# A decoder block on eight cores: the order of the head groups, and where the halo tokens are loaded

**Profiler page.** One profiled execution on the slowest core, in us unless ns is written; L12 is line 12 of the kernel. 1 busy time (PEld: TensorE's weight loads), 2 busy tenths in 40 slices (PEclk: granted clock), 3 DMA queues, 4 the chain that ended last, 5 costly groups with the idle time before them and its releaser, 6 DMA issues.

```text
span 1055.4 us, 16792 instructions; the slowest of 8 cores (1052.7 to 1055.4 us)
## 1 busy us (share of the span) xinstructions
PE 973.6 (92%) x5626; PEld 519.9 (49%) x5626; DVE 596.6 (57%) x837; ACT 370.4 (35%) x631; POOL 50.4 (5%) x62
## 2 busy tenths in 40 slices
PE   1566699999999699999999999999999999999997
PEld 1333477857587354444445444444444444444443
DVE  4444523568867654344456634847575656666477
ACT  4354414774566642222225533020212111121343
POOL 4000011000000010000000100000000000000000
PEclk9887899999999999999999999999999999999999
DMA  9934132142041398110244090050505040410033
GB/s 241 235 102 141 41 55 47 22 77 26 1 73 16 42 190 157 14 20 1 41 78 143 2 153 7 1 80 2 80 1 79 2 69 12 50 31 1 1 160 160
DMA packets 47121, 69.95 MB, mean 66 GB/s; under 512 B 3008, under 2 KB 31808, under 8 KB 47040
## 3 DMA queue, kind: packets, MB, share of 16 engines
q0 software_dynamic: 36704, 32.18, 22.5%
q1 hardware_dynamic: 10336, 36.71, 10.7%
HBM read 92.67 MB, written 8.39 MB: 96 GB/s over the span
## 4 chain that ended last, share of the span: by engine, by line
PE 86%; issue 4%; DMA 3%; DVE 3%; ACT 3%; DVEq 0%; POOL 0%; ACTq 0%; POOLq 0%
PE psf L397 63%; PE psf L441 9%; PE psf L445 6%; DMA arena<-w_in 3%; PE psf L452 3%; PE psf L475 1%; ACT arena L719 1%; PE psf L523 1%; PE psf L517 1%; PE psf L555 1%; ACT arena L710 1%; DVE arena L944 1%; PE psf L537 1%; PE psf L587 1%; DVE arena L924 1%
## 5 line engine op out<-in xcount | busy, mean ns | idle before, releaser
L397 PE MATMUL psf<-arena 128*128 128x512 bf16 x3072 | 665.5, 379 | 0.1
L397 PEld LDWEIGHTS psf<-arena 128*128 128x128 bf16 x3072 | 299.9, 98 | 359.2 <-issue 0.3
L825 ACT ACTIVATE arena<-psf 128x512 f32<-128x512 f32 x128 | 76.4, 597 | 309.7 <-PE psf L397 309.7
L1003 DVE SCALAR_TENSOR_TENSOR arena<-psf,arena 128x512 f32<-128x512 f32 x224 | 166.8, 750 | 30.6 <-PE psf L397 11.8
L441 PE MATMUL psf<-arena 128*128 128x512 bf16 (+1 forms) x480 | 126.1, 407 | 44.8 <-DVE arena L891 41.8
L991 DVE SCALAR_TENSOR_TENSOR arena<-psf,arena 128x512 bf16<-128x512 f32 x128 | 88.5, 691 | 138.0 <-ACT arena L825 138.0
L961 DVE TENSOR_TENSOR arena<-psf,arena 128x512 f32<-128x512 f32 x64 | 44.2, 691 | 96.9 <-PE psf L397 96.9
L441 PEld LDWEIGHTS psf<-arena 128*128 128x128 bf16 x480 | 47.4, 104 | 95.7 <-issue 60.4
L799 ACT ACTIVATE arena<-psf 128x512 f32<-128x512 f32 x64 | 38.1, 597 | 123.5 <-PE psf L397 123.5
L776 ACT ACTIVATE arena<-arena 128x512 bf16<-128x512 f32 (+1 forms) x98 | 60.2, 620 | 60.3 <-DVE arena L924 33.0
L712 ACT ACTIVATE arena<-psf 128x512 bf16<-128x512 f32 (+1 forms) x65 | 37.5, 579 | 89.8 <-PE psf L441 68.0
(11 more groups left out here) (70 smaller groups left out, 525.0 us busy)
## 6 DMA issues: line engine op xcount, KB each, us to landing
arena<-xh SPq DMA_DIRECT2D x48, 512.0 KB, 8.6
arena<-w_m POOLq DMA_DIRECT2D x16, 1024.0 KB, 16.1
arena<-w_in POOLq DMA_DIRECT2D x20, 512.0 KB, 8.7
y<-arena SPq DMA_DIRECT2D x16, 512.0 KB, 2.6
arena<-w_out POOLq DMA_DIRECT2D x1, 2048.0 KB, 23.9
arena<-btab SPq DMA_DIRECT2D x3, 512.0 KB, 3.6
arena<-w_po POOLq DMA_DIRECT2D x4, 384.0 KB, 7.6
arena<-gmix_b SPq DMA_DIRECT2D x1, 512.0 KB, 8.4
```

What stands on the lines that cost most here:

```text
L397: inst = pe.matmul(o, lhsT=l, rhs=r, start=i == 0, stop=i == len(pairs) - 1)
L825: act.activation(out=rtmp[no % 2], in_=w512(ps), func=AF.Relu).then_inc(relu_done, 1)
L1003: dve.scalar_tensor_tensor(out=hbuf[s][:, hs], in0=w512(full(dve, key)), scalar=r2[:, s:s + 1], in1=hbuf[s][:, hs], op0=ALU.mult, op1=ALU. ...
```

**Old kernel.**

| | us |
|---|---|
| median of 3 runs | 1057.77 (1057.54 to 1059.23) |
| the profiled execution, its own time | 1057.46 |
| its span on the slowest core | 1055.4 |
| TensorE busy in the span | 973.6 |
| VectorE busy | 596.6 |
| ScalarE busy | 370.4 |

**Computes.**

```python
ATT_GROUPS = ((128, 1), (512, 4), (2048, 16))      # (window, dilation), 4 heads of 64 each
u = _rmsnorm(h, norm_mix_g[l])
z = jnp.einsum('bsd,dn->bsn', u, w_in[l])
q, k, v, pz, ga, gp = jnp.split(z, offs, axis=-1)
a = _attention_branch(q, k, v).astype(dt)          # each group: keys t, t-d, .., t-window; 128x128 blocks by residue class
p = _pool_branch(pz, w_pool_grp[l], pool_scale[l]) # trailing means over 2, 4, 8, 16 tokens, then a map per group
merged = (jax.nn.sigmoid(ga) * jnp.einsum('bsc,cd->bsd', a, w_att_out[l])
          + jax.nn.sigmoid(gp) * jnp.einsum('bsc,cd->bsd', p, w_pool_out[l]))
h = h + jnp.einsum('bsd,de->bse', merged, w_out[l])
m = _rmsnorm(h, norm_mlp_g[l])
hid = jnp.square(jax.nn.relu(jnp.einsum('bsd,df->bsf', m, w_mlp_in[l])))
h = h + jnp.einsum('bsf,fd->bsd', hid, w_mlp_out[l])
return _rmsnorm(h, norm_final_g)
```

**Patch.** The groups are taken in the order 0, 1, 2. The input stage loads 17 tiles (16 of its own, one of halo) and computes group 0's maps. The other 20 halo tiles, gathered by residue class (4 for group 1, 16 for group 2), are loaded, normalised, transposed and mapped (the chain `hk`: keys and values of one tile) in the attention stages of groups 0 and 1. A slot now has two score tiles, one for each head of a pair, each by matmuls of 64 rows, whose operands lie in rows 0 to 63 and 64 to 127; queries are stored once, without zeros. The products follow one slot later. The reciprocal root is Exp(-0.5 Ln(x)) on ScalarE in place of Sqrt there and a reciprocal on VectorE. The pooling maps and means stand in the slots of group 2.

```diff
-NX = 6
-NXN = 4
+NX, NXH = 6, 2
+NXN, NXNH = 4, 2
+NUH = 2
 NST = 2
 NPT = 8
-LAG = 2
+LAG = 1
...
-W_ORDER = (["k2", "q2", "v2", "k1", "v1", "q1", "k0", "v0", "q0", "pz0", "pz1", "pz2"]
+W_ORDER = (["k0", "q0", "v0", "k1", "v1", "q1", "k2", "v2", "q2", "pz0", "pz1", "pz2"]
...
+X_TILES = [("main", s) for s in range(16)] + [(gi, r) for gi in (0, 1, 2) for r in range(DIL[gi])]
...
+    for T in range(4):
+        chains = [("k", 0, 0, T), ("k", 0, 1, T), ("q", 0, 0, T), ("q", 0, 1, T)] + v_pairs(0, 4 * T + 1, 4 * T + 5)
         for s, chain in enumerate(chains):
             out.append(chain)
-            if T < 7:
+            if s < 4 and T < 3:
                 out.append(("tr", 4 * T + 4 + s))
...
+def with_halo(chains, first, lo, hi, step):
+
+    out, at = chains[:first], first
+    for i in range(lo, hi):
+        n = first + int((i - lo + 1) * step) - at
+        out += [("tr", i)] + chains[at:at + 1] + [("hk", i)] + chains[at + 1:at + n]
+        at += n
+    return out + chains[at:]
+
+
+def pooling_maps():
+    def pz(cb):
+        return [("pz", cb, b, min(b + 2, 17)) for b in range(0, 17, 2)]
+
+    def means(cb):
+        return [("pool", ch, q0) for q0 in range(4) for ch in (2 * cb, 2 * cb + 1)]
+
+    wc = [("wc", m, half) for m in range(6) for half in range(2)]
+    out = pz(0) + [("gt", 0), ("gt", 1)] + means(0) + pz(1)
+    last = means(1) + pz(2)
+    for i, key in enumerate(last):
+        out.append(key)
+        if i >= 4 and i - 4 < 12:
+            out.append(wc[i - 4])
+    return out + means(2)
+
+
+
+BESIDE = {0: with_halo(maps(1), 4, 17, 21, 4), 1: with_halo(maps(2), 1, 21, 37, 1.375), 2: pooling_maps()}
...
+    def part(r, j):
+        lo, hi = max(j, 1), min(j + 1, nb)
+        return r, j, lo, hi - lo + 1
+
     if gi == 2:
-        return [(r, p, (1, 0)) for r in range(16) for p in range(2)]
+        return [(p, [part(r, j) for r in (2 * m, 2 * m + 1) for j in (1, 0)]) for m in range(8) for p in range(2)]
     if gi == 1:
-        return [(r, p, js) for r in range(4) for p in range(2) for js in ((1,), (2,), (3,), (4, 0))]
-    return [(0, p, (j,)) for p in range(2) for j in range(17)]
+        return [(p, [part(r, j) for j in js]) for r in range(4) for p in range(2) for js in ((1, 2), (3, 4, 0))]
...
+                if kind == "hk":
+                    made([("tr", key[1])])
+                    gi, r = X_TILES[key[1]]
+                    u = turned_in(key[1])
+                    for i in range(first, end):
+                        if i < 16:
+                            c, kc = divmod(i, 8)
+                            inst = pe.matmul(ps[:, c * 128:(c + 1) * 128], lhsT=w_at["k%d" % gi][:, kc, c * 128:(c + 1) * 128],
+                                             rhs=u[:, kc, :], start=kc == 0, stop=kc == 7)
                         else:
-                            moving = uT[:, kc, T * 512:(T + 1) * 512]
-                        inst = pe.matmul(ps[:, 0:n], lhsT=w[:, kc, c * 128:(c + 1) * 128], rhs=moving, start=kc == 0, stop=kc == 7)
-                    elif kind == "v":
-                        _, gi, n0, _ = key
-                        o = i // 8
+                            kc = i - 16
+                            inst = pe.matmul(ps[:, 256:512], lhsT=u[:, kc, :], rhs=w_at["v%d" % gi][:, kc, :],
+                                             start=kc == 0, stop=kc == 7)
+                elif kind in ("k", "q"):
...
+                    if slot < len(TILES[gi]):
+                        p, parts = TILES[gi][slot]
+                        made(made_of(gi, slot))
+                        ps = [claim(pe, ("s", gi, slot, hh)) for hh in range(2)]
+                        o = 0
+                        for i, (r, j, m, n) in enumerate(parts):
+                            for hh in range(2):
+                                rows = slice(64 * hh, 64 * hh + 64)
+                                inst = pe.matmul(ps[hh][:, o:o + 128 * n], lhsT=K[rows, r, p, j, :], rhs=Q[gi][rows, p, columns_of(r, m, n)],
+                                                 start=True, stop=True)
+                                if i == len(parts) - 1:
+                                    inst.then_inc(ps_full[at[("s", gi, slot, hh)][0]], 1)
+                            o += 128 * n
                     for key, first, end in PIECES[gi][slot]:
...
-                for hh in range(2):
-                    rows = slice(64 * hh, 64 * hh + 64)
-                    dst = Qz[gi][rows, 2 * c + hh, :].rearrange("p (r i) -> p r i", r=d)[:, :, n * T:n * T + n]
-                    out.append((rows, dst, lambda ps: ps[:, 0:512].rearrange("p (i r) -> p r i", r=d)))
-                return out
...
+                if kind == "q":
+                    if gi == 0:
+                        return [(Q[0][:, c, T * 512:(T + 1) * 512], w512)]
+                    n = 512 // d
+                    return [(Q[gi][:, c, :].rearrange("p (r i) -> p r i", r=d)[:, :, n * T:n * T + n], by_class[0])]
...
-                if i % 2:
-                    if i == 1:
+                act.activation(out=junk_a, in_=xs(i), func=AF.Square, accum_out=ss[:, i:i + 1]).then_inc(squared, 1)
+                n = STAT_OF[i]
+                lo, hi = X_STATS[n]
+                if i == hi - 1:
+                    if i == 0:
                         act.wait_ge(eps_set, 1)
                     act.wait_ge(squared, i + 1)
-                    act.activation(out=rs[:, i - 1:i + 1], in_=ss[:, i - 1:i + 1], func=AF.Sqrt, scale=1.0 / 1024.0,
-                                   bias=eps_c).then_inc(rooted, 1)
+                    act.activation(out=rs[:, lo:hi], in_=ss[:, lo:hi], func=AF.Ln, scale=1.0 / 1024.0, bias=eps_c).then_inc(logged, 1)
+                    act.wait_ge(logged, n + 1)
+                    act.activation(out=rstd[:, lo:hi], in_=rs[:, lo:hi], func=AF.Exp, scale=-0.5).then_inc(rstd_done, 1)
 
             for i in range(AHEAD_SQ):
                 square(i)
...
+            if kind == "pool":
+                _, ch, q0 = key
+                return [(pooled[:, ch, q0 * 512:(q0 + 1) * 512], w512)]
...
+                        if key[0] == "tr" and key[1] + 2 < 37:
+                            square(key[1] + 2)
...
+                else:
+                    if i >= 17 + NXH:
+                        sp.wait_ge(xn_done, i - NXH + 1)
+                    arrived = xh_in[(i - 17) % NXH]
+                gi, r = X_TILES[i]
+                if gi == "main":
+                    rows = slice(2048 + r * 128, 2048 + (r + 1) * 128)
+                else:
+                    rows = slice(2048 - 128 * DIL[gi] + r, 2048, DIL[gi])
+                sp.dma_start(out=xs(i), in_=xh[rows, :]).then_inc(arrived, 16)
```

More of the change, by code:

```diff
@@ L82, in chain_shape, with maps @@
         return (4 if key[1] % 3 == 1 else 2), 512
+    if kind == "pool":
+        return 4 * len(CH_PARTS[key[1]]), 240
     raise ValueError(key)
+CH_PARTS = ([(0, 0, 0, 128)], [(0, 128, 0, 64), (1, 0, 64, 64)], [(1, 64, 0, 128)],
+            [(2, 0, 0, 128)], [(2, 128, 0, 64), (3, 0, 64, 64)], [(3, 64, 0, 128)])
+def maps(gi):
+    return ([("k", gi, c, T) for T in range(4) for c in range(2)] + v_pairs(gi, DIL[gi], 16 + DIL[gi])
+            + [("q", gi, c, T) for c in range(2) for T in range(4)])
@@ L111 @@
-W_OF = {"pz": lambda key: "pz%d" % key[1], "k": lambda key: "k%d" % key[1], "kh": lambda key: "k%d" % key[1],
-        "q": lambda key: "q%d" % key[1], "v": lambda key: "v%d" % key[1]}
+            if T == 3 and s == 0:
+                out.append(("tr", 16))
+            if T == 3 and s == 2:
+                out.append(("hk", 16))
+    return out
+def with_halo(chains, first, lo, hi, step):
[5 more added lines that the diff above has]
+    return out + chains[at:]
@@ L410, in key_tokens, with chains_of @@
             return uT[:, :, t0:t0 + 127 * d + 1:d]
[L412 to L419, removed]
+        def chains_of(gi):
+            return [k for k in at if k[0] in ("k", "q", "v") and k[1] == gi] + [("hk", HALO[(gi, r)]) for r in range(DIL[gi])]
@@ new lines, in made_of @@
+        def made_of(gi, tile):
+            p, parts = TILES[gi][tile]
+            keys = []
+            for r, j, lo, n in parts:
+                if j == 0:
+                    keys.append(("hk", HALO[(gi, r)]))
+                elif gi == 2:
+                    keys += [("k", 2, p, T) for T in range(4)]
+                else:
+                    keys.append(("k", gi, p, (j - 1) // 4 if gi == 0 else j - 1))
+                for m in range(lo, lo + n):
+                    keys += [("q", 2, p, T) for T in range(4)] if gi == 2 else [("q", gi, p, (m - 1) // 4 if gi == 0 else m - 1)]
+            return keys
@@ L422, in pe_program, with values_of, made @@
+        def values_of(gi, u):
+            keys = []
+            for tile in UNITS[gi][u][1]:
+                for r, j, _, _ in TILES[gi][tile][1]:
+                    n = j * DIL[gi] + r
+                    if j == 0:
```

(115 more changed lines are left out.)

657 lines of the change are left out of this document (268 added, 389 removed).

**Effect.** The edit cost 2.6% of the run time.

The kernel became slower: 1086.8 us median of 4 runs (1084.29 to 1088.18) against 1058.5 us for the kernel before, a ratio of 1.0265 with a 95% interval of 1.0241 to 1.0288. The prediction was 1030 us (1012 to 1053).

What follows compares the result with a forecast made beforehand. TensorE was taken to set the time once attention runs, but not in the input stage. The terms -70 + 56 - 8 - 15 + 5 gave -32 us, of which 28 were kept: 1030 us, between 1012 and 1053.

Steps and rivals of the forecast that it cites:

- Input stage, -70 us: Input stage: 4 of 8 rounds leave, so attention is reached at about 102 us instead of about 172, 70 us earlier.
- Halo work on TensorE, +56 us: Attention stages, no TensorE slack: 20 halo tiles' transposes and matmuls, at 2.8 us each, add 56 us.
- Half-height scores, -15 us: Attention scores on TensorE: two heads on 64 rows each run side by side, saving about 15 us if they really overlap.
- Closing the idle time around pooling, -8 us: Pooling stretch: attention and maps beside the means close most of TensorE's 9 us of idle, 8 us in the sum.
- New waits, +5 us: Whole kernel: an allowance of 5 us added to the time for new waits.
- The rival that was named: Halo tiles' serial path through ScalarE and VectorE: some 4 us lost per tile over 16, about 1072 us; slower overall 0.13.

**Why the prediction was wrong.**

**The main cause: the quotients' stride.** Of the 28.3 us by which the kernel became slower, 22.6 hang on one operation that the prediction never priced (against the forecast of 1030 us the kernel is 57 us slow, and this is the largest part of it that was shown); without its stride the change is all but neutral (ratio 1.0035). With group 2 last, the attention result becomes ready by residue classes of 16 instead of by runs of 512 tokens, and VectorE writes its bf16 quotients to every 16th column. One takes 2.33 us in place of 0.68 us. With that write made contiguous (the tokens then stand in another order) and all else of the change kept, the kernel took 1064.2 instead of 1086.8 us; with that write made strided in the kernel before (the gates then wait once for all quotients, a wait that its trace never shows) it took 1088.7 instead of about 1060 us. In group 2's stage of the changed kernel, this line is the largest of VectorE (L1105; L1013 are the bias adds of the scores, L1039 the adds that accumulate the products with v; columns: count, busy us, mean ns, idle before):

```profile
L1105 DVE TENSOR_TENSOR arena<-arena 64x512 bf16<-64x512 f32 x16 | 37.3, 2332 | 0.3
L1013 DVE TENSOR_TENSOR arena<-psf,arena 128x512 f32<-128x512 f32 x32 | 20.6, 685 | 0.3
...
L1039 DVE TENSOR_TENSOR arena<-psf,arena 128x512 f32<-128x512 f32 x16 | 16.7, 1044 | 12.4 <-PE psf L649 12.3
```

The 16 quotients are 37.3 of the 95.5 us that VectorE is busy there. The chain of waits shows how they reach TensorE (start, us, what; L1013 are bias adds of scores, L598 matmuls of the combined pooling weights):

```profile
333.17 1.62 issue
334.79 2.30 DVE arena L1105
337.12 1.29 DVE arena L1013 x2
338.75 0.45 issue
341.13 0.95 PE psf L598 x2
```

While the quotient runs (L1105), the bias adds of the next scores (L1013) and the emptying of pooling tiles stand behind it on the in-order VectorE. TensorE has three PSUM banks for maps and three for scores, fills them and stops. Its idle time was 44 of 140 us in this stage, at a granted clock of 0.82 over the stage, between its two levels of 1.2 and 2.4 GHz.

**The step that failed.** The sum was "-70 + 56 - 8 - 15 + 5". It priced TensorE's work and allowed 5 us for all new waits. Point by point:

- Input stage, -70 us: right in kind and too small. Attention's first bias add came at 84.0 us, against 173.9 before: 90 us. The rounds took 12.2 and 12.6 us where a little under 17 was forecast; why they became shorter was not tested.
- Halo work on TensorE, +56 us: about right. By the busy times of its lines it is 58 us for the 20 tiles (47.6 us for keys and values of 21 tiles, and 160 transposes at 34.4 / 424 = 0.081 us). But a matmul's record outlasts the start of the next one, so a line's busy time counts time in which its neighbours already work. Counted in the timeline from each run of matmuls to the start of the next, the halo work took about 48 us.
- Half-height scores, -15 us: too large. The overlap itself is real. The Trainium skill says on its page TensorEngine Tiling (Array Packing), under Key Properties, that different tiles can load weights and multiply in parallel, and the trace agrees: four matmuls of 64 rows and 256 columns take 0.39 us, as long as one of 128 rows and 512 columns did. But the price was taken from busy times (37.1 us before, 20.6 after). Counted from each run of score matmuls to the start of the next matmul, they held TensorE 21 us before and 17 after: 4 us saved, not 15. Two pieces of the timelines, the kernel before (L523) and the changed one (L661), each with the matmul that follows (start, us, what):

```profile
325.50 0.38 PE L523 MATMUL psf<-arena 128*128 128x512 bf16 x1
325.72 1.15 PE L452 MATMUL psf<-arena 128*128 128x256 bf16 x9
```

```profile
220.81 0.39 PE L661 MATMUL psf<-arena 64*128 64x256 bf16 x4
221.14 0.51 PE L556 MATMUL psf<-arena 128*128 128x128 bf16 x6
```

  A score tile of 512 columns cost 0.22 us, and two of them together now cost 0.33. With the halo work, the forecast was 56 - 15 = 41 us and the count gives 48 - 4 = 44: two errors that nearly cancel.
- What follows, from the first bias add to the gates: 202 us before, so 240 us by the sum (202 + 56 - 15 - 8 + 5), and 324 us measured. The 84 us are where the forecast failed. Some 57 of them are idle time of TensorE (66 us; the sum leaves 12 - 8 + 5 = 9), and 27 are busy time, at a granted clock of 0.91 against 0.99 before.
- Closing the idle time around pooling, -8 us: wrong in sign. TensorE idled 9 us in the pooling stretch before, and 44 of 140 us in the stage that holds attention and pooling after. Even with the quotients' write contiguous and the halo tiles' statistics left out, it idled 24 of 112 us there.
- New waits, +5 us: this is the term that was mis-sized. The sum held no time of VectorE and ScalarE; it took their operations at the old durations and their turns for covered. Two losses of that kind measured 38.3 us: 22.6 for the strided write and 15.7 for the halo tiles' statistics.

**The rival that was named was real, but not the main one.** The prediction gave as its way to a slower kernel the halo tile's serial path, at some 4 us for each of 16 tiles if VectorE became the limit, and put the kernel at 1072 us then. That time does not follow: 64 us more than 1030 are 1094. Without square, Ln and Exp of those tiles the changed kernel took 1071.1 us, 15.7 us less, or about 0.8 us for each of the 20. VectorE was not full in group 1's stage (65 of 111 us), where 16 of the 20 stand; it waited 32.4 us for ScalarE's root of the next tile, and ScalarE waited 38.1 us for VectorE's bias adds.

**What would have been left.** With both losses out the kernel took 1048.5 us, 1% less than the kernel before, where 2.7% was forecast. The plan is worth at most that: this run also leaves out the statistics of 20 tiles, which the block needs, and has its tokens in another order. From the first bias add (86.5 us) to the gates' unbroken start (369.7 us) it still takes 283 us, 43 more than the sum says; the 20 us that the input stage gave beyond the forecast pay about half of them. In that run TensorE idles 36 us in the stretch, 27 more than the sum leaves, and is busy 247 us, 16 more than the sum's 231; nearly 5 of the 16 are gate matmuls done ahead of the unbroken start, and about 10 are the products with v (26.5 us, counted as above, where they had 21.7) and the pooling means (14.8 where they had 9.6). Why these became longer, and what each of the waits costs, stays open. Of the idle time 24 us fall between 252 and 364 us, at a clock of 0.86; the rows put most of those waits before the pooling tiles, whose evacuations come in bursts beside the scores, and the f32 add and Ln over the same stride of 16 tokens are dearer too (1.04 and 1.08 us against 0.69 and 0.63 us for contiguous ones). None of these was isolated by a run.

**Could it be read in advance?** The diff shows the new pattern plainly: the output of the quotient has r=16 classes inside a bf16 tensor. That the operation would cost more could be suspected; a row of the profile before did show that a stride has a price: ScalarE's copy of 128x512 f32 from PSUM to every 16th f32 column took 1037 ns, a contiguous one of the same size 597. For a bf16 write no row showed one, and it is dearer. The Trainium skill's page SBUF — State Buffer, in the section Door 1: The DMA port swizzle (why `[64,N]` ≈ `[32,N]`), says that SBUF has lines of 16 bytes and that each access that goes to a new line pays. The runs agree in direction: 2.33 us for a bf16 result 32 bytes apart, 0.68 us for a contiguous one. They also show that the price is not the same for all accesses: an f32 operand 64 bytes apart raised the quotient only to 1.01 us, and raised it not at all when the result was strided already (2.32 us with a contiguous operand). The measurement decides.

**What to carry to other kernels.**

When a reordering changes which index runs innermost, list every operation that now writes or reads with a stride, and time one of them before counting on the new order; an in-order engine passes each added microsecond on to everything behind it. A stage in which TensorE has no slack is not safe by its own sum: check the round trips between VectorE and ScalarE in one slot, since two engines that are busy 59% and 52% of the time can still wait for each other. And moving a stride from the writer to the reader is no cure by itself: read by TensorE, the same data took the kernel to 1105.1 us.

**What the runs showed of the hardware.**

- A VectorE product of 64 x 512 elements, f32 operands and bf16 result: 0.68 us contiguous, 1.01 us with one f32 operand at 64 bytes and a contiguous result, 2.33 us with the result at 32 bytes, whatever the operand (2323, 2324 and 2332 ns in three kernels). That is 4.5 ns for each column written.
- An f32 add of 128 x 512 from PSUM into SBUF at 64 bytes, read and written in place, took only 1.04 us (0.69 us contiguous), and 1.09 us at 16 bytes, in group 1. So a strided f32 write costs far less than a strided bf16 write, as far as two different operations can be compared; why was not tested.
- TensorE reading a bf16 moving operand with 256 bytes between neighbouring columns lost 0.64 us for each matmul of 512 columns, by the whole kernel's time.
- Score matmuls of 64 rows, on rows 0 to 63 and 64 to 127 in turn, overlap: four of 256 columns take 0.39 us in the records, as one of 128 rows and 512 columns does (0.38 us). From the first one's start to the next other matmul 0.33 us pass, where the 128-row one had 0.22.
